# Hybrid decoder step: one expert's gate and up weights issued without two waits

**Trace summary.** How to read it: one execution, slowest core, us unless ns; L and a number is a source line. 1 busy time by engine, 2 the same in 40 slices (tenths; PEclk the granted TensorE clock), 3 DMA queues, 4 the chain that set the end, 5 groups by cost and what they waited for, 6 DMA issues and landing times.

```text
span 931.4 us, 12859 instructions
## 1 busy us (share of the span) xinstructions
PE 827.0 (89%) x5348; PEld 643.5 (69%) x5348; DVE 408.5 (44%) x790; ACT 275.7 (30%) x532; POOL 73.7 (8%) x96
## 2 busy tenths in 40 slices
PE   2899999999899999999999999997999878778850
PEld 2799999788677878899999997877533323233320
DVE  5546635677734666732313156558022211212128
ACT  6476112333434336522222233111211101101113
POOL 1202100000001110000000001000111010110010
PEclk8999999999999999999999999998899989989885
DMA  9341622010324332222222165149999999999946
GB/s 318 108 136 51 219 76 85 1 46 1 91 52 141 122 118 75 83 69 91 69 91 68 46 226 192 46 157 397 349 410 419 418 421 420 421 420 421 414 151 236
DMA packets 67560, 178.73 MB, mean 192 GB/s; under 512 B 7312, under 2 KB 42352, under 8 KB 56096
## 3 DMA queue, kind: packets, MB, share of 16 engines
q1 hardware_dynamic: 55984, 144.46, 41.3%
q0 software_dynamic: 10832, 31.04, 9.6%
q10 hardware_dynamic: 688, 2.43, 0.7%
HBM read 165.34 MB, written 21.36 MB: 200 GB/s over the span
## 4 chain that ended last, share of the span: by engine, by line
PE 66%; SPq 13%; DVE 9%; DMA 7%; ACT 4%; issue 1%; POOL 0%; POOLq 0%; ACTq 0%; DVEq 0%
PE bank L1729 15%; PE bank L1731 15%; PE bank L1730 15%; SPq L585 9%; PE bank L2119 6%; SPq L589 4%; DMA wgu<-in_w_exp_up 4%; PE bank L2143 2%; PE bank L1939 1%; PE bank L1839 1%; DVE ring L1175 1%; DMA ring<-in_w_out 1%; PE bank L1959 1%; PE bank L1968 1%; DMA ring<-in_w_q 1%
## 5 line engine op out<-in xcount | busy, mean ns | idle before, releaser
L1729 PE MATMUL bank<-hT,ring 128*128 128x288 f32 (+4 forms) x608 | 183.8, 302 | 9.1 <-POOL osb L670 6.7
L1731 PE MATMUL bank<-hT,ring 128*128 128x288 f32 (+4 forms) x608 | 181.4, 298 | 0.0
L2119 PE MATMUL bank<-wgu,XT 128*64 128x512 f32 x512 | 125.5, 646 | 31.8 <-DMA wgu<-in_w_exp_up 30.1
L1729 PEld LDWEIGHTS bank<-hT,ring 128*128 128x128 f32 (+1 forms) x608 | 114.8, 189 | 15.5 <-issue 11.9
L2119 PEld LDWEIGHTS bank<-wgu,XT 128*64 128x64 f32 x512 | 43.8, 148 | 111.2 <-issue 109.2
L1731 PEld LDWEIGHTS bank<-hT,ring 128*128 128x128 f32 (+1 forms) x608 | 115.0, 189 | 0.6
L1175 DVE TENSOR_TENSOR ring<-ring,ring 128x2048 fp32r<-128x2048 f32 (+2 forms) x32 | 66.9, 2091 | 100.0 <-ACT ring L833 99.9
L833 ACT ACTIVATE ring<-ring 128x2048 fp32r<-128x2048 f32 (+2 forms) x32 | 55.1, 1724 | 109.0 <-PE bank L1731 109.0
L1730 PE MATMUL bank<-hlo_r,ring 128*128 128x288 f32 x240 | 71.2, 297 | 0.0
L1661 DVE TENSOR_TENSOR act<-bank,sil 128x256 f32<-128x256 f32 x16 | 6.8, 425 | 146.3 <-PE bank L2129 138.1
L1730 PE MATMUL bank<-osb,ring 128*128 128x296 f32 (+4 forms) x224 | 67.9, 303 | 0.0
(11 more groups left out here) (361 smaller groups left out, 1523.2 us busy)
## 6 DMA issues: line engine op xcount, KB each, us to landing
wd<-in_w_exp_down SPq DMA_DIRECT2D x32, 1024.0 KB, 25.8
wgu<-in_w_exp_gate SPq DMA_DIRECT2D x28, 1024.0 KB, 26.2
wgu<-in_w_exp_up SPq DMA_DIRECT2D x28, 1024.0 KB, 27.8
ring<-in_w_in SPq DMA_DIRECT2D x17, 1024.0 KB, 5.2
ring<-in_w_in SPq DMA_DIRECT2D x8, 512.0 KB, 4.6
s<-in_state_gla POOLq DMA_DIRECT2D x4, 1024.0 KB, 6.1
out<-s POOLq DMA_DIRECT2D x4, 1024.0 KB, 5.1
ring<-in_w_gla_br SPq DMA_DIRECT2D x4, 1024.0 KB, 5.3
```

The source lines that it names most:

```text
L1729: pe.matmul(out, sh, mh, start=first, stop=False)
L1731: return pe.matmul(out, sl, mh, start=False, stop=last)
L2119: ins = pe.matmul(bk[t, :].rearrange("p (h f) -> p h f", h=2), XT[:, kc, t], wgu[n][a][:, :, kc, :], start=(kc == 0), stop=(kc == KC - 1))
```

**Timings so far.**

| what | value |
|---|---|
| median of three runs | 937.71 us |
| the profiled execution's own time | 932.99 us |
| its span in the profile | 931.4 us |
| TensorE (PE) busy | 827.0 us, 89% |
| VectorE, ScalarE, GpSimd busy | 44%, 30%, 8% |
| moved by DMA | 178.73 MB, mean 192 GB/s |
| chain that ended last | PE 66%, SyncE's queue 13%, DVE 9%, DMA 7% |
| SyncE's wait at L608 for the first gather | 24.8 us |

**Task.**

```python
def hier_moe(u, w_rg, b_rg, w_re, b_re, w_g, w_u, w_d):
    t = u.reshape(-1, D_MODEL)                 # 576 tokens x 1024
    g_logits = (t @ w_rg + b_rg)
    g_idx = jnp.argmax(g_logits, axis=-1)      # 1 of 4 groups
    e_logits = (t @ w_re + b_re).reshape(-1, N_GROUPS, EXP_PER_GROUP)
    e_in = jnp.einsum('ng,nge->ne', one_hot(g_idx), e_logits)
    top_v, top_i = lax.top_k(e_in, TOP_K)      # 2 experts of the group
    ...
    for e in range(N_EXPERTS):
        he = jax.nn.silu(t @ w_g[e]) * (t @ w_u[e])
        y = y + combine[:, e:e + 1] * (he @ w_d[e])
```

**Change tried.** The gate and up transfers of the third pair's first expert (2 MB into `wgu4`) are issued right behind the second pair's weights, ahead of SyncE's waits for the last router product and for the first gather. The other transfers of the pair stay behind both waits, and the identity products stay.

```diff
                 gate_up_in(expert(1, a), 1, a)
             for a in range(2):
                 down_in(expert(1, a), 1, a)
+            gate_up_in(expert(2, 0), 2, 0)
             wait_full(sp, ("rt", TILES - 1))
             sp.wait_ge(gathered[0], 16)
-            gate_up_in(expert(2, 0), 2, 0)
             down_in(expert(2, 0), 2, 0)
             gate_up_in(expert(2, 1), 2, 1)
             down_in(expert(2, 1), 2, 1)
```

**Predicted.** The prediction took the expert-weight transfers to bound the kernel from the experts on, so only filling the DMA hole counts: 937.7 - 3 = 934.7 us; it predicted 934.8 us, range 931.2 to 938.4.

**Outcome.** The kernel now needs 0.58% less time.

With the change the kernel takes 929.41 us (median of 20 runs, 924.52 to 934.06); the kernel before took 935.67 us (median of 20 runs, 929.39 to 938.48; the three of the first measurement are among them). The ratio is 0.9942 with a 95% interval of 0.9922 to 0.9962: 5.4 us less, with 3.6 to 7.3 us inside the interval (the two medians by themselves are 6.3 us apart).

A forecast was written before the change was run, and what follows sets the result against it.

The forecast's parts named there:

- The step that the stream bounds: From router to experts and on: expert weight transfers bound the kernel, DMA share 1.02 at 420 GB/s from 700 to 860 us.
- TensorE should not notice: At the first transposes: identity products fill the time until 660.0 us, 5 us of slack after the gather landed at 654.9.
- near 658: First gather, issued at 651.5 us: with 2 MB beside it, it should land near 658 us, late but inside the slack.
- the stream never runs dry: Weight stream after the gathers: it never runs dry, so the lead stays to the end.
- the most that can be won is the idle 3.4 us; I count 3 us: DMA engines, 650 to 658 us: idle 3.4 us is the most to win; 3 us counted, some idle lying inside the gathers.
- the other gathers still keep the engines busy: After the first gather lands: held-back weight issues follow at once, while the other gathers still occupy the DMA engines.
- The rival: First gather beside the weights takes 10.1 us, landing at 661.6; remaining issues 6.7 us later, about 939.5 us; slower: chance 0.08.

The follow-up runs named there:

- 1 MB early: Against the changed kernel, only the gate weights of the third pair's first expert go ahead of the two waits, the up weights behind them; ratio to before 0.9944.

**Why the prediction was right in its mechanism and short in its size.**

**The cause.** The kernel before left a hole in the stream of expert weights while SyncE waited for the first gather (the small transfer that brings the first pair's token rows), and the expert stage is bound by that stream (share 1.02 at 420 GB/s from 700 to 860 us). Issuing 2 MB ahead of the wait filled part of it: the DMA engines moved 4.0 MB in the 12 us around the gathers in place of 3.0 MB, and from the first gather to the end of the span the kernel took 275.9 us in place of 279.9 and 279.3 us in two profiles of before. The time fell by 5.4 us (3.6 to 7.3 us). With only the wait for the first gather taken out, so that 6 MB go early and no hole is left, it fell by 6.2 us (ratio 0.9934, 0.9905 to 0.9963); the wait for the last router product stood in that kernel, so it was the gather's wait that made the hole. Counted from the first gather's issue, the eleventh pair of experts, whose product waits for weights in every kernel here, started 5.0 us earlier than before there, 4.0 us earlier with the change and 2.4 us earlier with 1 MB early.

**The step that the stream bounds and "TensorE should not notice": right as to the start, not in all of it.** The first gather landed 7.0 us after its issue, close to the 6.5 us that were forecast ("near 658"), and TensorE's first transposes began 8.6 us after it, as before (8.5 us). But the stream does depend on TensorE once more: the fourth pair's transfers wait for the first product. Identity products, which nothing reads, fill TensorE's time ahead of it. With the first product ending 2.0 to 2.5 us later, once through 12 pieces of them more and once through 12 fewer, after which it began at half clock, the eleventh pair began 1.5 us later in both runs. The prediction's "the stream never runs dry" was too bold: in the changed kernel the stream fell to 266 and 336 GB/s for 4 us, 22 us after the gather's issue, and in the kernel before to 377 and 317 to 326 GB/s, 24 us after it.

**The step that failed: "the most that can be won is the idle 3.4 us; I count 3 us".** The forecast priced the hole by the mean busy share of the 16 DMA engines: 3.4 us idle, nearly all of it to be filled. Both halves of that missed, in opposite directions. Of the idle share only 1.7 us was removed (3.3 - 1.6), since the forecast's "the other gathers still keep the engines busy" did not come true: the 2 MB were through before the first gather had landed, and from 6 to 8 us after its issue the share was 0.37 at 115 GB/s. Yet the gain was more than the 3 us counted: 5.4 us by the time, 4.0 us at the eleventh pair and about 3.8 us at the end of the span. So the ceiling by mean idle share is no ceiling, and that the forecast came within 1 us of the 4.0 us is luck in part.

The landings show where the 4.0 us comes from. A transfer reports in sixteen parts, 64 for a pair's gate and up weights, the product waits for all 64, and the trace has the time of each. On the mean those of the eleventh pair landed 139.2 and 139.3 us after the first gather's issue in two profiles of before and 137.3 us after it with the change: 2.0 us earlier, close to the 1.7 us of idle removed and to the 0.8 MB, 1.9 us at 420 GB/s, that the changed kernel is ahead 60 us after the gather. The last of the 64 landed at 146.9 and 147.2 us before and at 143.1 us with the change: 4.0 us earlier. So half of the gain is idle time filled, and half is that the parts came closer together: the last one trailed the mean by 7.7 and 8.0 us before and by 5.8 us with the change. Before, the last part came 1.6 and 1.7 us behind the 63rd, with the change 0.2 us.

The other kernels agree. With only the gather's wait taken out, 3.3 us of idle went, the mean landing came 3.6 us earlier and the last one 5.0 us. With SyncE made to wait for the fourth gather, the third pair's weights were issued 4.1 us later, with 2.7 us more idle by share and 1.4 MB fewer moved, 3.4 us at 420 GB/s; the mean landing came 3.8 us later, but the last one only 1.3 us, and the time did not change (0.9993, 0.9965 to 1.0021). There the last part trailed the mean by 5.4 us, the least of all.

Where the stream ends the same unevenness can be seen in the share, which falls more slowly before. The last columns are clock, DMA share and GB/s; the kernel before, over some 7 us:

```profile
885.00:886.00 1.00, 1.00 (x8) 0.36 (x5) 0.00 (x0) 0.00 (x0) 0.00 (x0) 1.00 0.83 344
886.00:887.00 1.00, 1.00 (x7) 0.36 (x5) 0.00 (x0) 0.00 (x0) 0.00 (x0) 1.00 0.62 250
887.00:888.00 1.00, 1.00 (x8) 0.49 (x6) 0.00 (x0) 0.00 (x0) 0.00 (x0) 1.00 0.49 205
888.00:889.00 1.00, 1.00 (x8) 0.36 (x5) 0.00 (x0) 0.00 (x0) 0.00 (x0) 1.00 0.40 164
889.00:890.00 1.00, 1.00 (x7) 0.35 (x5) 0.00 (x0) 0.00 (x0) 0.00 (x0) 1.00 0.18 74
890.00:892.00 2.00, 1.91 (x10) 0.51 (x6) 1.56 (x3) 0.06 (x1) 0.00 (x0) 1.00 0.05 20
```

and the changed kernel, over 4 us:

```profile
879.00:880.00 1.00, 0.90 (x6) 0.27 (x6) 0.00 (x0) 0.00 (x0) 0.00 (x0) 1.00 0.83 340
880.00:881.00 1.00, 1.00 (x8) 0.36 (x6) 0.09 (x1) 0.00 (x0) 0.00 (x0) 1.00 0.71 295
881.00:882.00 1.00, 1.00 (x6) 0.29 (x4) 1.00 (x2) 0.00 (x0) 0.00 (x0) 1.00 0.49 205
882.00:883.00 1.00, 1.00 (x6) 0.14 (x2) 0.47 (x2) 0.00 (x0) 0.00 (x0) 1.00 0.20 82
```

Why the parts were further apart before is argued, not shown. It fits a kernel in which the weights were issued 3.4 us after the first gather, with three gathers still moving, while the change issues its next weights after 7.0 us. The landings do not say which engine they belong to; which of them lags, and why, stays open.

The Trainium skill ("DMA: Bandwidth & Descriptors", section "Why a DMA increments its semaphore by 16 and not by 1") says that a transfer runs on up to 16 engines which finish independently, each reporting when its own part has landed, and that only the full count means that all is there. The landings agree: the last sixteen of the eleventh pair's 64 parts came in over 4.5 us before and over 3.0 us with the change, and the product started 0.1 us behind the last one.

**The rival, a first gather that lands after 10.1 us and a time of about 939.5 us, did not come.** With 2 MB beside it the gather took 7.0 us, and even with 6 MB queued, where the gathers took 8.5 us at least, TensorE started when it always had. The Trainium skill ("DMA: Bandwidth & Descriptors", section "Queues, rings and completion order") says that each engine takes turns between the queues that have work, at the grain of packets; the traces agree in direction, 3.4 us alone and 7.0 us beside the weights.

**The range and the chances.** The measured 929.41 us lies 5.4 us under the forecast of 934.8 us and 1.8 us under the range. The forecast stood on a base of 937.71 us, the median of three runs; over 20 runs it is 935.67 us, which makes 2.0 us of the miss. The other 3.4 us is gain: 2.9 us was forecast, and the medians are 6.3 us apart. By the ratio the gain is 5.4 us, 0.58%, just past the bound of 0.5% under which it was placed with a chance of 0.72; the interval, 0.38 to 0.78%, holds that bound. The profiles account for 3.4 to 4.1 us of it; the remaining 1.3 to 2.0 us lie within the interval's width and are left unexplained.

**What to carry to other kernels.**

Where a stream of transfers bounds a stage, look for the place where its queue waits for a small transfer of another queue, and put large ones that need no such wait ahead of it: what matters is that something is queued until the wait ends, and the price (a gather of 7.0 us in place of 3.4 us) is free as long as other work covers it. The mean DMA share prices the mean landing, but a product waits for the last part: here the share was wrong by a factor of two in both directions (1.7 us of idle removed gave 4.0 us, 2.7 us added cost 1.3 us). So compare the last landings. Compare profiles from an event next to the change, since what lies before it moved by 6.5 us between eight executions, with no difference in the instructions on its path.

**What the runs showed of the hardware.**

- A 0.5 MB gather landed 3.4 us after its issue with the DMA engines nearly free, 7.0 us beside 2 MB of queued weights, and 8.5 us or more beside 6 MB.
- Four gathers with nothing beside them held the mean DMA share at 0.16 to 0.61 and moved 33 to 180 GB/s; the same gathers with 6 MB of weights queued beside them ran at shares of 1.01 and more.
- In the kernel before, TensorE was busy for 1.4 us from 646 to 650 us at a granted clock of 0.95; from 651.47 to 659.47 us the clock was 0.50, the 1.2 GHz level, with TensorE busy all the time, and behind that it rose to 1.00. With the last identity products left out, TensorE started 1.3 us earlier and finished its first product 2.0 us later: the product's 32 matmuls began at 0.50 and took 9.62 us, against 7.09 us at full clock.
- The last of the 64 parts of the eleventh pair's gate and up weights landed 5.4 to 8.0 us behind their mean; the spread was largest where the third pair's weights were issued among the first gathers (7.7 and 8.0 us) and smallest where they were issued behind the fourth (5.4 us).
- There are stretches with a DMA share near 1 and only 238 to 336 GB/s, against 420 GB/s elsewhere, within 12 us of the first issue of the fourth pair's half-size transfers. What slows the stream there stays open.
